# Own-token products in one plain fp32 pass, a reordered attention stage, and sample products four heads side by side

### What does this kernel compute?

```python
def reference(x_prompt, x_sample, cache_k, cache_v, state_ret, page_table, ...):
    # D_MODEL 1024, SEQ 1024, 8 sample sequences of 8 tokens, 512 cached tokens each; FFN 2816
    xn = rms_norm(hp, norm_mix_g[l])                       # hp: prompt tokens
    qa, ka, va, qr, kr, vr, gr, g_a, g_b = project_in(xn, w_in[l], pos_p)
    oa = diff_attn_prompt(qa, ka, va, lam)                 # 8 heads: softmax1 - lam * softmax2, causal
    s_p, orr = retention_prompt(qr, kr, vr, log_gamma)     # 4 heads, key 256, value 512
    hp = hp + merge_out(oa, orr, gr, g_a, g_b, b_gate[l], subln_g[l], lam_init, w_pa[l], w_pb[l], w_o[l])
    hp = hp + swiglu(rms_norm(hp, norm_ffn_g[l]), w_gu[l], w_down[l])
    xn = rms_norm(hs, norm_mix_g[l])                       # hs: sample tokens
    qa, ka, va, qr, kr, vr, gr, g_a, g_b = project_in(xn, w_in[l], pos_s)
    oa = diff_attn_sample(qa, ka, va, cache_k[l], cache_v[l], page_table, lam)
    s_s, orr = ret_chunk(state_ret[l].astype(F32), qr.astype(F32), kr.astype(F32), vr.astype(F32), log_gamma)
    hs = hs + merge_out(oa, orr, ...)
    hs = hs + swiglu(rms_norm(hs, norm_ffn_g[l]), w_gu[l], w_down[l])
    ...
def merge_out(oa, orr, gr, gate_a, gate_b, ...):
    a = rms_plain(oa) * subln_g * (1.0 - lam_init)
    r = rms_plain(orr) * jax.nn.silu(gr)
    m = jax.nn.sigmoid(gate_a + ba) * (a @ w_pa) + jax.nn.sigmoid(gate_b + bb) * (r @ w_pb)
    return m @ w_o
```

### What was edited?

Only the panels of `ka`, `va`, `kr` and `X` (32 of 194) are still split. Own-column products read the panel as loaded and multiply it in plain fp32 with 136 unsplit columns; the halves of activations and the folds are gone. The ring has 8 slots, and 6 more from `vr` 8 on. The first two key panels are multiplied together, block by block as x arrives; x squares are summed on VectorE instead of GpSimd; the small constant loads become one table. Rotation uses one VectorE shuffle for four ScalarE copies. Attention of head h runs while keys of head h+2 are made. Attention and retention outputs of the sample are made with tokens on partitions, four heads in four groups of 32 rows; the head norm of the attention output is taken along a row and needs no spreading. Sample steps stand between `X`, `vr` and `pa` panels.

```diff
+SPLIT_KINDS = ("ka", "va", "kr", "X")
...
-    s = [("ka", 0), ("norm", 0), *take(2), ("bc", 0), *take(1), ("kt", 0), *take(3), ("qa", 0),
-         ("qa", 1), ("ka", 1), ("va", 0)]
-    for p in range(1, DH // 2):
-        h = 2 * p - 2
-        s += [("ka", 2 * p), *take(1)] + ([("O", h - 1)] if h else []) + [("S", h), ("W", h), ("ka", 2 * p + 1), ("T", h),
-              ("qa", 2 * p), ("O", h), ("qa", 2 * p + 1), *take(1), ("S", h + 1), ("W", h + 1), ("va", p), ("T", h + 1)]
-    s += take(1) + [("O", 5), ("S", 6)] + take(4) + [("W", 6), ("T", 6)] + take(1) + [("O", 6), ("S", 7), ("ret_tables", 0)]
-    s += take(4) + [("W", 7), ("T", 7)] + take(1) + [("O", 7)]
+    s = [("k01", 0), ("norm", 0), *take(4), ("bc", 0), ("kt", 0), *take(1), ("qa", 0), ("kt", 1), ("qa", 1),
+         ("sv", 0), *take(1), ("sw", 0), ("va", 0)]
+    for h in range(DH):
+        more = h + 2 < DH
+        s += [("S", h)] + take(1)
+        if h % 2 == 0:
+            s += ([("ka", h + 2)] if more else take(2)) + [("W", h)] + take(1) + [("T", h)]
+            s += ([("qa", h + 2)] if more else take(1)) + ([("sv", h // 2 + 1)] if more else []) + [("O", h)]
+        else:
+            if more:
+                s += [("ka", h + 2), ("W", h), ("sw", h // 2 + 1), ("T", h), ("qa", h + 2), ("O", h), ("va", h // 2 + 1)]
+            else:
+                s += take(2) + [("W", h)] + take(1) + [("T", h)] + take(1) + [("O", h), ("ret_tables", 0)]
     for i in range(RH):
-        s += [("kr", i), ("qr", i), *take(2), ("sc", i)]
-    s += list(own) + [("gates", 0)]
-    for d in range(KD):
-        s += [("X", d), ("sig", d)]
-    s += [("vr", e) for e in range(8)]
-    for h in range(DH):
-        s += [("saK", h)] + ([("vr", 8 + h // 2)] if h % 2 else [])
-    s += [("saS", 0), ("vr", 12), ("vr", 13), ("saW", 0), ("vr", 14), ("saT", 0), ("vr", 15), ("rsT", 0), ("rP", 0), ("saO", 0),
-          ("aQ", 0), ("rsO", 0), ("rQ", 0), ("aN", 0), ("rN", 0), ("aB", 0), ("aL", 0), ("rB", 0)]
-    for f in range(KD):
-        s += [("pa", f)] + ([("rG", f)] if f < RH else []) + ([("rL", f - 1)] if 1 <= f <= RH else [])
+        s += [("kr", i)] + ([("oN", 0)] if i == 1 else []) + [("qr", i), *take(2 if i < 3 else 0), ("sc", i)]
+    s += list(own)
+    s += [("pages", 0), ("gates", 0), ("X", 0), ("sig", 0), ("aT", 0), ("X", 1), ("sig", 1), ("X", 2), ("sig", 2)]
+    for d in range(3, 7):
+        s += [("saK", 2 * (d - 3)), ("X", d), ("saK", 2 * (d - 3) + 1), ("sig", d)] + ([("saS", 0)] if d == 4 else [])
+    s += [("X", 7), ("sig", 7), ("saS", 1), ("vr", 0), ("saW", 0), ("vT", 0), ("vr", 1), ("vr", 2), ("saT", 0), ("vr", 3),
+          ("saO", 0), ("rV", 0), ("rG", 0)]
+    for h in range(1, RH):
+        s += [("vr", VE * h + e) for e in range(VE)] + [("rV", h), ("rG", h)] + ([("rK", 0), ("saX", 0)] if h == 1 else [])
+    s += [("pa", 0), ("pa", 1), ("rN", 0), ("pa", 2), ("rsO", 0), ("pa", 3), ("pa", 4), ("rB", 0), ("pa", 5), ("rsX", 0)]
+    s += [("rM", h) for h in range(RH)] + [("pa", 6), ("pa", 7)]
     for f in range(KD):
         s += [("pb", f), ("rsS", f)]
     s += [("wo", f) for f in range(KD)]
-    for n in range(NP_GU + 2):
+    for n in range(NP_GU + 1):
         s += [("gu", n)] if n < NP_GU else []
         s += [("hN", 0)] if n == 0 else []
-        s += [("gv", n - 1)] if 1 <= n <= NP_GU else []
-        s += [("gw", n - 2)] if n >= 2 else []
+        s += [("gv", n - 1)] if n >= 1 else []
     s += [("down", f) for f in range(KD)] + [("fN", 0)]
     return s
...
-    _by = "pool" if _n % 3 == 2 or _early and _n > HEAD else "dve"
...
+        by[n] = "pool" if (kind, i) == ("ka", 1) or kind == "ka" and i > 1 or kind in ("va", "kr", "X") and i % 2 else "dve"
...
-    def pe_fold(pe, key, n, moving, width, ready=None):
...
+    def pe_tile(pe, out, n, moving, ready=None):
+        panel_is_loaded(pe, n)
         for k in range(KD):
             if ready is not None:
                 ready(k)
-            both = moving(k)
-            pe.matmul(single(key)[:, 0:2 * width].rearrange("p (j n) -> p j n", j=2), w_h[:, n % SLOTS, k, :], both,
-                      start=k == 0, stop=False)
-            last = pe.matmul(single(key)[:, 0:width], w_l[:, n % SLOTS, k, :], both[:, 0, :], start=False, stop=k == KD - 1)
+            last = pe.matmul(out, block_of(n, k), moving(k), start=k == 0, stop=k == KD - 1)
         return last
-    def dve_fold(dve, key, out, width=NO):
-        single_is_full(dve, key)
-        nc.vector.tensor_reduce(out, single(key)[:, 0:2 * width].rearrange("p (j n) -> p n j", j=2), AX.X, ALU.add).then_inc(
-            free_single(key), 1)
...
+        def first_keys(_):
+            for k in range(KD):
+                pe.wait_ge(x_split, k + 1)
+                for h in range(2):
+                    if k == 0:
+                        pe_split_panel(pe, h)
+                    last = all_tokens_at(("ka", h), h, k)
+                    if k == KD - 1:
+                        last.then_inc(wide_full, 1)
+        def x_moving(k):
+            return x_own[:, k, :]
...
-            pe_fold(pe, key, n, x_own, NO).then_inc(single_full, 1)
+            pe_tile(pe, single(key)[:, 0:NO], n, x_moving).then_inc(single_full, 1)
+        def own(i):
+            if i == 0:
+                pe.wait_ge(x_owned, KD)
+            own_tile(("own", i), FIRST["own", i])
...
+        def sample_values(p):
+            key, n = ("sv", p), FIRST["sv", p]
+            for j in range(2):
+                panel_is_loaded(pe, n + j)
+            s = SLOT[n]
+            assert SLOT[n + 1] == s + 1 < SLOTS
+            take_single(pe, key)
+            for a in range(2):
+                for g in range(4):
+                    k = 4 * a + g
+                    last = pe.matmul(single(key)[Q * g:Q * (g + 1), 0:2 * P].rearrange("p (j n) -> p j n", j=2), x_own[:, k, NO - Q:NO],
+                                     raw[:, s:s + 2, k * P:(k + 1) * P], start=a == 0, stop=a == 1)
+            last.then_inc(single_full, 1)
...
-            key = ("va", p, NB)
-            take_single(pe, key)
-            view = single(key)[:, 0:4 * DS].rearrange("p (l j n) -> p j l n", l=2, j=2)
-            for j in range(2):
-                for k in range(KD):
-                    both = x_hl[:, k, :, SEQ:T]
-                    pe.matmul(view[:, j], w_h[:, s + j, k, :], both, start=k == 0, stop=False)
-                    last = pe.matmul(view[:, j, 0], w_l[:, s + j, k, :], both[:, 0, :], start=False, stop=k == KD - 1)
-            last.then_inc(single_full, 1)
...
             take_single(pe, key)
             for t in range(NB):
-                last = pe.matmul(single(key)[:, 0:P], v_sb[:, h // 2 % 2, t, h % 2 * DV:(h % 2 + 1) * DV],
-                                 s_sb[:, 1, t * P:(t + 1) * P], start=t == 0, stop=t == NB - 1)
+                last = pe.matmul(single(key)[:, 0:P], s_sb[:, 1, t * P:(t + 1) * P],
+                                 v_sb[:, h // 2 % 2, t, h % 2 * DV:(h % 2 + 1) * DV], start=t == 0, stop=t == NB - 1)
             last.then_inc(single_full, 1)
...
+                for j, (w, part) in enumerate(((high(n), 0), (high(n), 1), (low(n), 0))):
+                    for b in range(2):
+                        last = pe.matmul(wide(key)[:, b, 0:SXH], w[:, t, :], sx[:, t, part, b * SXH:(b + 1) * SXH],
+                                         start=t == 0 and j == 0, stop=t == NB - 1 and j == 2)
             last.then_inc(wide_full, 1)
...
-            for h in range(DH):
-                out = single(key)[:, h * DS:(h + 1) * DS]
+            for half in range(2):
+                out = lambda hh: single(key)[Q * hh:Q * (hh + 1), half * DV:(half + 1) * DV]
                 for j in range(NPG):
-                    pe.matmul(out, vpage[:, j, h * DV:(h + 1) * DV], sa_wt[:, j * 64 + h * DS:j * 64 + (h + 1) * DS],
-                              start=j == 0, stop=False)
-                last = pe.matmul(out, v_new[0:DS, h * DV:(h + 1) * DV], sa_wt[0:DS, NPG * 64 + h * DS:NPG * 64 + (h + 1) * DS],
-                                 start=False, stop=True)
+                    for hh in range(HALF):
+                        h = HALF * half + hh
+                        pe.matmul(out(hh), sa_wt[:, half, j, Q * hh:Q * (hh + 1)], vpage[:, j, h * DV:(h + 1) * DV],
+                                  start=j == 0, stop=False)
+                for hh in range(HALF):
+                    last = pe.matmul(out(hh), sa_wn[Q * hh:Q * hh + DS, half, :],
+                                     v_new4[Q * hh:Q * hh + DS, half * DV:(half + 1) * DV], start=False, stop=True)
             last.then_inc(single_full, 1)
...
-                pe.matmul(out, v_rs[0:DS, e * P:(e + 1) * P], new_sc[:, h, :], start=True, stop=False)
-                for ab in range(2):
-                    last = pe.matmul(out, state[:, 2 * h + ab, e % 4 * P:(e % 4 + 1) * P], rqd[:, h, ab, :], start=False,
-                                     stop=ab == 1)
```

(241 more changed lines are left out.)

1164 lines of the change are left out of this document (601 added, 563 removed).

### Where does the old version spend its time?

How to read it: one execution, slowest core, us unless ns; L and a number is a source line. 1 busy time by engine, 2 the same in 40 slices (tenths; PEclk the granted TensorE clock), 3 DMA queues, 4 the chain that set the end, 5 groups by cost and what they waited for, 6 DMA issues and landing times.

```text
span 1049.2 us, 13987 instructions; the slowest of 8 cores (1021.0 to 1049.2 us)
## 1 busy us (share of the span) xinstructions
PE 907.0 (86%) x5930; PEld 856.0 (82%) x5930; DVE 409.5 (39%) x533; ACT 366.4 (35%) x534; POOL 493.4 (47%) x361
## 2 busy tenths in 40 slices
PE   4689979989979669999998997689997987888896
PEld 3689879989979569999997887578987877878895
DVE  5820231241430451431333111031056566778775
ACT  5723343353352331311212332232123434454442
POOL 4691551562452443635547335640006433898741
PEclk9889899999999868888898998885568988999898
DMA  8440131130233320331331116830024656666572
GB/s 270 136 143 24 49 99 30 43 120 15 78 84 104 103 91 31 101 104 38 101 120 42 62 40 219 265 110 21 1 89 145 211 187 205 219 212 202 200 234 69
DMA packets 40334, 120.99 MB, mean 115 GB/s; under 512 B 6480, under 2 KB 10832, under 8 KB 40016
## 3 DMA queue, kind: packets, MB, share of 16 engines
q1 hardware_dynamic: 39120, 115.90, 34.6%
q0 software_dynamic: 1152, 4.19, 1.3%
HBM read 116.05 MB, written 4.03 MB: 114 GB/s over the span
## 4 chain that ended last, share of the span: by engine, by line
PE 57%; DVE 16%; ACT 8%; POOL 8%; issue 5%; DMA 4%; SPq 3%; DVEq 0%; POOLq 0%
PE psum L460 18%; PE psum L518 9%; PE psum L418 6%; PE psum L593 5%; DVE w_l L398 5%; ACT w_h L393 4%; DMA raw<-in_w_vr 3%; POOL w_l L398 3%; PE psum L420 2%; ACT swap L849 2%; PE psum L570 2%; SPq L1536 2%; PE psum L694 1%; PE psum L762 1%; DVE hid L1359 1%
## 5 line engine op out<-in xcount | busy, mean ns | idle before, releaser
L398 POOL TENSOR_TENSOR w_l<-raw,w_h 128x1024 fp32r<-128x1024 f32 x125 | 298.8, 2403 | 274.5 <-ACT w_h L393 274.4
L393 ACT CAST w_h<-raw 128x1024 fp32r<-128x1024 f32 x194 | 195.9, 1044 | 142.0 <-DMA raw<-in_w_kr 68.0
L460 PE MATMUL psum<-x_hl,w_h 128*128 128x344 f32 x768 | 155.3, 342 | 21.7 <-DVE x_hl L1065 20.3
L460 PEld LDWEIGHTS psum<-x_hl,w_h 128*128 128x128 f32 x768 | 135.9, 209 | 26.1 <-issue 12.2
L398 DVE TENSOR_TENSOR w_l<-raw,w_h 128x1024 fp32r<-128x1024 f32 x69 | 114.1, 1669 | 46.3 <-ACT w_h L393 46.3
L418 PE MATMUL psum<-x_hl,w_h 128*128 128x272 f32 x384 | 108.7, 374 | 15.4 <-DVE zg L426 8.0
L418 PE MATMUL psum<-hg_hl,w_h 128*128 128x272 f32 x352 | 95.3, 365 | 21.1 <-POOL w_l L398 14.6
L518 PE MATMUL psum<-w_h,x_hl 128*128 128x256 f32 x512 | 92.0, 283 | 6.9 <-POOL w_l L398 6.9
L418 PEld LDWEIGHTS psum<-x_hl,w_h 128*128 128x128 f32 x384 | 83.1, 216 | 18.0 <-DVE zg L426 8.5
L420 PE MATMUL psum<-x_hl,w_l 128*128 128x136 f32 x384 | 92.7, 241 | 0.0
L418 PEld LDWEIGHTS psum<-hg_hl,w_h 128*128 128x128 f32 x352 | 73.0, 207 | 22.7 <-issue 18.3
(11 more groups left out here) (277 smaller groups left out, 1717.2 us busy)
## 6 DMA issues: line engine op xcount, KB each, us to landing
raw<-in_w_gu SPq DMA_DIRECT2D x44, 512.0 KB, 4.5
raw<-in_w_down SPq DMA_DIRECT2D x22, 512.0 KB, 4.4
raw<-in_w_gr SPq DMA_DIRECT2D x16, 512.0 KB, 7.4
raw<-in_w_gate SPq DMA_DIRECT2D x16, 512.0 KB, 4.7
raw<-in_w_vr SPq DMA_DIRECT2D x16, 512.0 KB, 8.8
raw<-in_w_pb SPq DMA_DIRECT2D x16, 512.0 KB, 4.6
x_raw<-in_x_t SPq DMA_DIRECT2D x8, 516.0 KB, 11.3
raw<-in_w_ka SPq DMA_DIRECT2D x8, 512.0 KB, 5.2
```

Of the source, the lines that this page charges most:

```text
L393: nc.scalar.copy(w_h[:, n % SLOTS, :, :].rearrange("p k n -> p (k n)"), raw[:, n % SLOTS, :]).then_inc(panel_high, 1)
L398: ops.tensor_tensor(flat(w_l), raw[:, n % SLOTS, :], flat(w_h).bitcast(F), ALU.subtract).then_inc(low_ready[LOW[n][0]], 1)
L460: last = pe.matmul(wide_thirds(key)[:, c, :], w[:, n % SLOTS, k, :], x_hl[:, k, part, c * C3:(c + 1) * C3], start=k == 0 and j == 0, stop= ...
```

### What were the times without the change?

| | |
|---|---|
| median of 3 runs | 1039.51 us (1035.69 to 1084.93) |
| span of the profiled execution, slowest core | 1049.2 us (cores 1021.0 to 1049.2) |
| TensorE matmul / weight load busy | 907.0 us (86%) / 856.0 us (82%) |
| VectorE / ScalarE / GpSimd busy | 409.5 / 366.4 / 493.4 us |
| chain that ended last | PE 57%, DVE 16%, ACT 8%, POOL 8%, issue 5%, DMA 4%, SPq 3% |
| moved by DMA | 120.99 MB, mean 115 GB/s, queue 1 34.6% busy |
| mean granted TensorE clock, core by core | 0.868 to 0.903 |

### What did the forecast say?

TensorE was taken to set the time, busy 907 of 1049 us, the rest mostly waits for split panels or small sample products. 1039.5 - 51 - 40 - 30 - 15 - 25 + 15 gave about 893; predicted 890 us, 850 to 940.

### Did it help?

Faster: a run takes 10.9% less time than it did.

The changed kernel takes 936.43 us (median of 6 runs, 920.0 to 973.52) against 1035.82 us of the kernel before beside it. In some runs one or two pairs of cores are granted a lower clock (0.85 to 0.90, the others 0.93), and with the slow runs left out the ratio is 0.891 (95% interval 0.886 to 0.897): it is 11% faster. In the profile after, cores 0 and 1 end at 941 us and the other six at 914.5 to 917.7 us, so stages are read on core 6 (915.9 us). Before, core 6 is the slowest core (1049.2 us; the median of the eight is 1031.0), so where a stage of before is compared with after, the median of its eight cores is given.

The account below looks back on a forecast made before the run.

Parts of the forecast that it names:

- One large term: Attention stage: covering the softmax and doing the sample values wide was to take 25 us off.
- the loss put down to dearer products: Some 48 own panels that keep TensorE full were to pay about 50 ns a block more, plus 15 us.
- `pb`, `wo`, `gu` and `down` 51 us off: Last stages without split: `pb` and `wo` fall by about 30 us, `gu` by 17, `down` by 4.
- Own products pay 50 ns a block more where TensorE is full, plus 15 us: Some 48 own-column panels that keep TensorE full before the change: about 50 ns a block dearer, adding 15 us.
- Sample part 40 us: Sample steps, about 708 to 788 us: wider products in four row groups, no head spread, panels between, 40 us off.
- `vr` 30 us off: The `vr` stretch before the sample part waits on panels in the short ring; 30 us off.
- Start 15 us off: Start of the kernel: two key panels at once and fewer small loads give 15 us.
- Attention with its softmax covered, 25 us off: Attention stage: softmax covered and the sample values done wide give 25 us.
- Slower by over 2%, given a chance of 0.03: Whole kernel: the outcome that the change makes it slower by over 2%, chance 0.03.

### Why the prediction came out near, and where it missed

The forecast was 890 us with a range of 850 to 940 and 95% for faster by over 2%. Measured were 936.43 us against 1035.82 of the kernel before: the direction was right and the time stood near the upper end of the range. One large term had the wrong sign, the loss put down to dearer products came but from waits, and misses in the last stages cancelled in part.

**The main cause of the gain is that own-column panels are no longer split.** Given alone to the kernel before, unsplit panels with plain fp32 products took it from 1042.1 to 948.6 us. With the same plain products but every panel still split and waited for, it took 1028.7 us, 0.990 of before (interval 0.985 to 0.994). So the form of the product is worth 1% and the split about 8%. The forecast named this mechanism for the last stages: 2.5 us a panel because of the split, not because of TensorE. That was right.

**`pb`, `wo`, `gu` and `down` 51 us off: measured 58, and the near hit is in part luck.** From the first `pb` product to the end the median of the cores fell from 248.3 to 190.5 us (core 6 after). The forecast counted the 92 us from 788 us on as `pb` and `wo`, 3.8 us a panel, and took 30 us off them. But at 789 us a `pa` panel begins; the first `pb` product starts at 800.6 us. The two lines are from the timeline of before, the two windows under them are `pb` with `wo`, and `gu` (core 6):

```profile
789.12 0.40 PE L418 MATMUL psum<-a_hl,w_h 128*128 128x272 f32 x1 [2.90 <-POOL w_l L398]
...
800.62 0.57 PE L762 MATMUL psum<-r_hl,w_h 128*128 128x272 f32 x1 [2.54 <-issue]
```

```profile
800.67:869.67 69.00, 61.29 (x401) 53.84 (x401) 41.05 (x59) 25.92 (x41) 29.84 (x27) 0.91 0.59 193
869.67:987.00 117.33, 98.77 (x721) 97.36 (x722) 90.30 (x104) 56.55 (x91) 91.90 (x97) 0.88 0.63 200
```

So the 24 panels of `pb` and `wo` took 69.0 us, 2.9 us each, and 54.5 us after: 14.5 us went and not 30. `gu` went from 117.3 to 83.6 us, 34 us and not 17, and the rest some 10 us and not 4. There the miss is the price of a panel. It was set at 2.16 us, for a clock of 0.9, as the waiting kernel had it; in the windows after, on core 6, the granted clock was 1.00 and a panel took 1.85 us.

**Own products pay 50 ns a block more where TensorE is full, plus 15 us: the price was wrong, and the 5 us that were lost there are waits.** The old pair of products took 240 ns at clock 1.00, the plain one 232 ns. The plain product was priced at 270 ns, for a mixed clock, and the old pair as about 50 ns cheaper, the author's estimate, which no row and no run shows (48 panels of eight blocks would then give 19 us, not 15); at the same clock the pair is the dearer one. In the stage of `kr` and the scores, where many of them lie, the kernel before took 152.6 us on four cores at clock 1.00, and with the unsplit plain products alone 151.4 us on all eight. The changed kernel took 158.2 us, 5 us more than the median of before (153.4), with two own panels fewer. TensorE was busy as long; it waited longer, 8.2 us of it for the step that copies the retention queries out of PSUM (L1343). The windows of the stage: before on core 0, before on core 6, whose clock was low there and which is no measure of the gain, and after on core 6:

```profile
394.10:546.70 152.60, 141.38 (x1003) 139.24 (x1002) 51.01 (x95) 31.44 (x38) 77.70 (x57) 1.00 0.28 89
```

```profile
393.65:558.20 164.55, 156.29 (x1001) 154.49 (x999) 51.26 (x95) 31.44 (x38) 77.32 (x57) 0.84 0.27 82
```

```profile
424.80:583.00 158.20, 141.08 (x970) 139.25 (x968) 59.44 (x79) 17.16 (x26) 28.38 (x36) 0.96 0.27 81
```

**Sample part 40 us and `vr` 30 us off: right in kind, low in size.** From the last `X` product to the first `pb` product, 167.3 us (median) became 74.7 us, 93 us less. The unsplit panels and the sample products both stand behind it. The sample's products with cached values took 1.80 us for every four of 8 columns, where the granted clock was 0.50 (720 to 760 us); four heads side by side, sixteen of 128 columns take about 1.1 us, at clock 1.00. From `X` to the FFN norm the kernel before took 314.4 us, with unsplit plain products alone 265.6 us, and the changed kernel 200.7 us; the last 65 us are the sample steps, their place between panels and the longer ring together. How they divide was not tried.

```profile
669.36 1.08 PE L774 MATMUL psum<-vpage,sa_wt 128*32 128x128 f32 x32
```

This line is from the timeline of core 6 of the changed kernel (start us, us, instructions at the end, two for one product). A plain product of 128x128 by 128 columns took 229 ns in the kernel before, at clock 1.00 (200.4 to 206 us). Here sixteen with 32 columns of weights end in 1.08 us, 68 ns each. A quarter of 229 ns is 57 ns, so the 68 ns would fit four groups at the same time; that is a reading, since what one product with 32 columns of weights takes alone was not measured.

**Start 15 us off: measured 6, and not shown to come from the new start.** The start to the first value panel fell from 79.1 (median) to 72.8 us. With the unsplit products alone the start of before took 69.0 us, so nothing shows that two key panels at once and fewer small loads gained anything; in the changed kernel TensorE waits 6.5 us just before the first value panel, for a copy of the sample's values on ScalarE (L974).

**Attention with its softmax covered, 25 us off: wrong, it became 38 us longer,** 352.0 us against 313.9 us (median) from the first value panel to the first `kr`. This is what separates the forecast from the result. The forecast read the new order as if each engine did what was ready. VectorE kept the program's order: rotating the keys of head h+2 stands before the weighing of head h, and VectorE stood idle for 8.2 us before it, until TensorE had finished those keys; for the last 7 of them the weighing's input was ready. The timeline of the changed kernel, core 6, head 0, whose exponentials were done at 106.1 us:

```profile
113.28 1.31 DVE L1255 STREAM_SHUFFLE swap<-psum 128x1032 f32<-128x1032 f32 x1
114.74 1.23 DVE L1261 TENSOR_TENSOR kt<-psum,tables 128x1032 f32<-128x1032 f32 x1
114.79 2.36 POOL L1605 TENSOR_TENSOR swap<-swap,tables 128x1032 f32<-128x1032 f32 x1 [40.99 <-DVEq L1257]
...
115.96 1.21 DVE L1312 TENSOR_TENSOR coef<-sums,neg_lam 128x1 f32<-128x1 f32 x1
...
117.23 2.35 POOL L1611 TENSOR_TENSOR kt<-kt,swap 128x1032 f32<-128x1032 f32 x1
117.40 3.27 DVE L1316 SCALAR_TENSOR_TENSOR s_sb<-s_sb,coef 128x1024 f32<-128x1024 f32 x1
```

The weighing could have run about ten us earlier, under the keys' products. TensorE had one own panel of 2 us in hand and then waited 5.6 us, over all heads 41.9 us. Some 3 us of this head's wait are two VectorE steps that ran slower beside GpSimd: L1312 took 1.21 us and L1316 3.27 us, where they took 0.14 and 1.28 us once the weighing stood first and the panels were split earlier. With the weighing put before the keys that wait was 3.6 us, the stage 296.6 us, and the kernel 901.3 us. The second loss is of the same kind: the key panels of heads 3, 5 and 7 are split in the very step that multiplies them, behind the value panels, and TensorE waited 11 us for each, 33.0 us. With the split up to ten steps ahead 2.3 us of that wait were left. With both edits the stage took 265.3 us and the kernel 868.9 us, below the forecast.

So the changed kernel gains little on the kernel before with the unsplit products alone: cores 2 to 7 end at 914.5 to 917.7 us, and there the eight end at 914.0 to 935.5 us, median 923.1. What the new order and the sample part win after `X`, 65 us, attention gives back to 49 us (about 4 of them for two own panels that moved into it), and the start and `kr` take 11 more.

**Slower by over 2%, given a chance of 0.03, did not come.** From the first `pb` product to the end of `gu`, where plain products ran without a gap, six cores were granted 1.00. Cores 0 and 1 ran the same products without a gap and were granted 0.81 there at first, to about 850 us; they ended 25 us later (941 against 916 us). That plain products lower the clock is not shown by these windows.

### What carries over to other kernels?

Price a two-part product with its preparation: here the matmuls were equal (240 and 232 ns a block) and the splitting, spread over three other engines, cost 8% of the time. When steps are reordered from one list that all engines follow, look at each engine's queue: here a step that was ready at 106.1 us started at 117.4 us, behind one that waited for TensorE, and filling TensorE with other work did not help while its partner engine was held by that very work (the stage became 38 us longer). When a wait is removed, read the clock again: in the attention stage it rose from 0.87 to 0.94.

### What did the runs show of the hardware?

**Taking waits out shortened the stage by more than the waits.** Taking 38.3 us of waits out of the attention stage shortened it by 55.4 us, and the granted clock rose from 0.87 to 0.94; with both edits 86.7 us went and the clock was 0.99. The windows of the stage, the changed kernel (core 6) and with the weighing first (core 5):

```profile
72.78:424.80 352.02, 274.50 (x1918) 259.35 (x1918) 98.85 (x127) 62.83 (x110) 64.15 (x46) 0.87 0.22 66
```

```profile
68.84:365.42 296.58, 257.39 (x1918) 243.00 (x1919) 93.54 (x126) 63.90 (x111) 60.41 (x46) 0.94 0.25 82
```

The same 1918 instructions kept TensorE busy 274.5 us in one and 257.4 us in the other. That the clock rose because the waits went was not tried by itself; it rose with each of the edits.

**VectorE and GpSimd steps took longer side by side, not all of them.** The weighing (L1316) took 3.27 us beside GpSimd's rotation and 1.28 us when it ran alone; in the timeline above it ends 1.1 us after GpSimd's step. Even a product of 128x1 (L1312) took 1.21 us there and 0.14 us for the same head in the kernel with both edits. The duration rows of L1316 (min/median/max ns), the changed kernel and with the weighing first:

```profile
L1316 DVE SCALAR_TENSOR_TENSOR s_sb<-s_sb,coef x8: 1283/3269/3271, 117.4 to 416.0; 128x1024 f32<-128x1024 f32 x8
```

```profile
L1316 DVE SCALAR_TENSOR_TENSOR s_sb<-s_sb,coef x8: 1283/1285/1286, 102.0 to 357.7; 128x1024 f32<-128x1024 f32 x8
```

In the timeline above L1312 ends at 117.17 us, where GpSimd's step at L1605 ends (117.15 us). It went the other way once: the first L1605, beside a VectorE product (L1249, 1.23 us), took 3.41 us, where its median is 2.36 us. L1261, the VectorE product that reads PSUM, ran beside L1605 in 1.23 us and left it at 2.36 us. What the slow pairs contend for was not tried.
